# Neighbourhood bias: expanded on the chip from its table, by overlapping loads and a row-flip product

**Trace summary.** The page is one execution under the profiler, slowest core; times in us unless marked ns, Lnnn a source line. Parts: engine busy times, 40 slices in busy tenths (PEclk is TensorE's granted clock), DMA queues, the critical chain, the costliest instruction groups (busy, mean ns, idle before and its releaser), DMA issues.

```text
span 2093.5 us, 30142 instructions
## 1 busy us (share of the span) xinstructions
PE 2016.0 (96%) x10678; PEld 1646.4 (79%) x10678; DVE 859.4 (41%) x1320; ACT 672.1 (32%) x1063; POOL 937.9 (45%) x423
## 2 busy tenths in 40 slices
PE   4899999999999999999999999999999899989998
PEld 2677777887667888878877887788778777989998
DVE  5323123438763124633123345322334775574313
ACT  3222222234453223421222243222223444444333
POOL 2244434453112443344434344444434433867886
PEclk7999999999999999999999999999999999999999
DMA  8354665243112333444455235534533522655564
GB/s 288 126 189 134 215 202 168 69 107 120 45 41 60 90 100 91 131 160 150 121 161 167 71 114 162 181 108 141 170 112 93 145 76 66 180 151 151 165 181 127
DMA packets 436977, 278.89 MB, mean 133 GB/s; under 512 B 25219, under 2 KB 398461, under 8 KB 436653
## 3 DMA queue, kind: packets, MB, share of 16 engines
q1 hardware_dynamic: 401868, 206.79, 33.5%
q10 hardware_dynamic: 34944, 71.05, 9.6%
q0 software_dynamic: 96, 0.16, 0.0%
HBM read 276.92 MB, written 1.05 MB: 133 GB/s over the span
## 4 chain that ended last, share of the span: by engine, by line
PE 82%; issue 7%; DVE 5%; POOL 4%; DMA 1%; ACT 1%; ACTq 0%; POOLq 0%; SPq 0%; DVEq 0%
PE bank L1194 25%; PE bank L1195 24%; PE bank L1196 24%; POOL w_lo L421 4%; PE bank L1264 3%; DVE u_lo L866 1%; PE bank L1515 1%; PE bank L1450 1%; PE bank L1272 1%; PE bank L1497 1%; DVE tmp L853 1%; DMA tok_rows<-in_ctx 0%; PE bank L1397 0%; DMA dft_tok<-in_c_dft_tok 0%; DVE rstd L1024 0%
## 5 line engine op out<-in xcount | busy, mean ns | idle before, releaser
L421 POOL TENSOR_TENSOR w_lo<-w_raw,w_hi 128x1024 fp32r<-128x1024 f32 (+2 forms) x412 | 935.3, 2285 | 1143.1 <-ACT w_hi L453 1143.1
L1194 PE MATMUL bank<-u_hi,w_hi 128*128 128x512 f32 (+1 forms) x2016 | 739.5, 367 | 23.8 <-DVE u_lo L866 20.9
L1195 PE MATMUL bank<-u_lo,w_hi 128*128 128x512 f32 (+1 forms) x2016 | 725.8, 360 | 0.0
L1196 PE MATMUL bank<-u_hi,w_lo 128*128 128x512 f32 (+1 forms) x2016 | 725.1, 360 | 0.0
L1194 PEld LDWEIGHTS bank<-u_hi,w_hi 128*128 128x128 f32 x2016 | 385.1, 191 | 105.7 <-issue 41.4
L453 ACT ACTIVATE w_hi<-w_raw 128x1024 fp32r<-128x1024 f32 (+2 forms) x412 | 385.6, 968 | 172.5 <-PE bank L1196 167.1
L1196 PEld LDWEIGHTS bank<-u_hi,w_lo 128*128 128x128 f32 x2016 | 384.7, 191 | 57.5
L1195 PEld LDWEIGHTS bank<-u_lo,w_hi 128*128 128x128 f32 x2016 | 385.3, 191 | 54.9 <-issue 1.4
L911 DVE TENSOR_TENSOR hf<-bank,sg 128x512 f32<-128x512 f32 (+1 forms) x85 | 53.2, 626 | 579.7 <-ACT sg L548 579.7
L1194 PE MATMUL bank<-h_hi,w_hi 128*128 128x512 f32 (+1 forms) x704 | 257.3, 366 | 3.6 <-DVE x L895 3.1
L548 ACT ACTIVATE sg<-bank 128x512 f32<-128x512 f32 (+1 forms) x85 | 46.3, 545 | 653.0 <-PE bank L1196 652.8
(11 more groups left out here) (149 smaller groups left out, 1594.7 us busy)
## 6 DMA issues: line engine op xcount, KB each, us to landing
w_raw<-in_ffn_w_in SPq DMA_DIRECT2D x176, 512.0 KB, 3.8
mod_w<-in_mod_w ACTq DMA_DIRECT2D x64, 1024.0 KB, 7.3
w_raw<-in_w_in SPq DMA_DIRECT2D x68, 512.0 KB, 3.7
w_raw<-in_ffn_w_out SPq DMA_DIRECT2D x64, 384.0 KB, 3.4
w_raw<-in_ffn_w_out SPq DMA_DIRECT2D x64, 320.0 KB, 3.3
mod_first<-in_mod_w SPq DMA_DIRECT2D x4, 2048.0 KB, 14.1
w_raw<-in_w_o SPq DMA_DIRECT2D x16, 512.0 KB, 3.9
w_raw<-in_w_in SPq DMA_DIRECT2D x16, 256.0 KB, 3.8
```

Source lines behind the costliest of these rows:

```text
L421: pool.tensor_tensor(w_lo[:, slot, 0:n, :], w_raw[:, slot, 0:n, :], w_hi[:, slot, 0:n, :].bitcast(F32), ALU.subtract).then_inc(S("w_lo_rea ...
L1194: pe.matmul(dst, w_hi[:, slot, kk, :], hi_[:, ka, 0:n], start=start, stop=False)
L1195: pe.matmul(dst, w_hi[:, slot, kk, :], lo_[:, ka, 0:n], start=False, stop=False)
L1196: return pe.matmul(dst, w_lo[:, slot, kk, :], hi_[:, ka, 0:n], start=False, stop=stop)
```

**Old kernel.**

- time, median of 3 runs: 2095.26 us (2093.73 to 2095.34)
- the profiled execution: time / span: 2095.26 us / 2093.5 us
- TensorE busy (products): 2016.0 us, 96%
- VectorE busy: 859.4 us, 41%
- ScalarE busy: 672.1 us, 32%
- GpSimd busy: 937.9 us, 45%
- DMA: 278.89 MB in 436977 packets, mean 133 GB/s
- head stage and rounds of layer 0: about 486 to 645 us
- head stage and rounds of layer 1: about 1653 to 1765 us

**Reference program.**

```python
col = jnp.arange(GRID_W)                                   # GRID_W = 64
cs = jnp.clip(col - NA_WIN_W // 2, 0, GRID_W - NA_WIN_W)   # NA_WIN_W = 16
band = (col[None, :] >= cs[:, None]) & (col[None, :] < cs[:, None] + NA_WIN_W)
dc = jnp.clip(col[None, :] - col[:, None], -(NA_WIN_W - 1), NA_WIN_W - 1) + NA_WIN_W - 1
...
dr = rs + jnp.arange(kh) - r + NA_WIN_H - 1                # rs = 0, kh = 4 rows
bias = rpb[:, dr[:, None, None], dc[None, :, :]]           # rpb: (4 heads, 15, 31) per layer
s_loc = jnp.einsum("bqhd,bikhd->bhqik", q_row, k_blk) * scale + bias
s_loc = jnp.where(band[:, None, :], s_loc, -jnp.inf)
p = softmax(concatenate([s_loc, s_ctx]))
```

**Patch.** The expanded bias is no longer an input; the raw table `na_rpb` is. For each grid row r of the queries and each head, one load reads overlapping windows of the table: partition step 1 element, so that partition p holds the bias row of query column 63 - p. Each load is 64 partitions x 4 rows x 64 floats, 256 bytes in one piece, 64 KB in all; there are 16 per layer, issued by ScalarE in groups of 4, 6 and 6 inside the head stage. A product with a constant 128x128 matrix (`flip`, a new constant, loaded by GpSimd at the start) turns the partitions round, in four units per layer through bank 7, and VectorE evicts each result, adding the band mask, back over the bias tile. Entries outside the table's window hold neighbouring values, which the mask covers.

```diff
         g0, g1, g2 = (("gate", j) for j in range(3))
+        flips = [("flip", j) for j in range(4)]
         if l == DEPTH - 1:
-            return [([nk0], [nk1]), ([nq0], [nq1]), ([nv0], [("vt", 1)]), ([nv1], [("vt", 2)]), ([g0], []), ([g1], []), ([g2], [])]
-        return [([nk0], [nk1]), ([], []), ([nq0], []), ([], []), ([nq1], []), ([], []),
+            return [([nk0], [nk1, flips[0]]), ([nq0], [nq1, flips[1]]), ([nv0], [("vt", 1), flips[2]]),
+                    ([nv1], [("vt", 2), flips[3]]), ([g0], []), ([g1], []), ([g2], [])]
+        return [([nk0], [nk1, flips[0]]), ([], [flips[1]]), ([nq0], [flips[2]]), ([], [flips[3]]), ([nq1], []), ([], []),
                 ([nv0], [("vt", 1)]), ([nv1], [("vt", 2)]), ([g0], []), ([], []), ([g1], []), ([], []), ([g2], [])]
...
-        for dst, name in ((head_mean, "c_head_mean"), (rope_swap, "c_rope_swap"), (band, "c_band")):
+        for dst, name in ((head_mean, "c_head_mean"), (rope_swap, "c_rope_swap"), (flip, "c_flip"), (band, "c_band")):
             pool.dma_start(dst[:], t[name]).then_inc(const_loaded, 16)
...
             act.dma_start(rope_cs, t["c_rope"]).then_inc(S("rope_loaded"), 16)
-            act.dma_start(bias[:], t["na_bias"][l]).then_inc(S("bias_loaded"), 16)
             act.dma_start(dft_chan[:], t["c_dft_chan"]).then_inc(S("dft_loaded"), 16)
             act.dma_start(dft_tok[:], t["c_dft_tok"]).then_inc(S("dft_loaded"), 16)
+
+            def load_bias(r, h):
+                width = 2 * WIN_W - 1
+                first = ((l * NA_HEADS + h) * (2 * WIN_H - 1) + WIN_H - 1 - r) * width + WIN_W - GRID_W
+                src = bass.AP(tensor=t["na_rpb"].tensor, offset=first, ap=[[1, GRID_W], [width, ROWS], [1, GRID_W]])
+                p0 = (r % 2) * GRID_W
+                dst = bias[p0:p0 + GRID_W, r // 2, h, :].rearrange("p (i k) -> p i k", k=GRID_W)
+                act.dma_start(dst, src).then_inc(S("bias_loaded"), 16)
...
             square_head(2)
+            for b in range(4):
+                load_bias(b // NA_HEADS, b % NA_HEADS)
             root_head(1)
             hi_ahead(8)
             square_head(3)
+            for b in range(4, 10):
+                load_bias(b // NA_HEADS, b % NA_HEADS)
             root_head(2)
             hi_ahead(9)
             square_head(4)
+            for b in range(10, 16):
+                load_bias(b // NA_HEADS, b % NA_HEADS)
             root_head(3)
...
-            def mask_bias(j):
-                dve.wait_ge(S("bias_loaded"), 16 * (l + 1))
-                part = bias[:, j // 2, 2 * (j % 2):2 * (j % 2) + 2, :].rearrange("p h (i k) -> p (h i) k", k=GRID_W)
-                dve.tensor_tensor(part, part, band[:].unsqueeze(1).to_broadcast([P, 2 * ROWS, GRID_W]), ALU.add)\
-                   .then_inc(S("bias_ready"), 1)
+            def flip_kept(j):
+                dve.wait_ge(S("flipped"), 4 * l + j + 1)
+                dve.tensor_tensor(bias[:, j // 2, 2 * (j % 2):2 * (j % 2) + 2, :].rearrange("p h (i k) -> p (h i) k", k=GRID_W),
+                                  bank[:, 7, :].rearrange("p (i k) -> p i k", k=GRID_W),
+                                  band[:].unsqueeze(1).to_broadcast([P, 2 * ROWS, GRID_W]), ALU.add).then_inc(S("bias_ready"), 1)
...
-                if p < 4:
-                    mask_bias(p)
+                for kind, at in before + after:
+                    if kind == "flip":
+                        flip_kept(at)
...
-            pe.wait_ge(const_loaded, 16 * 3)
+            pe.wait_ge(const_loaded, 16 * 4)
...
                 if kind in ("head", "gate"):
                     pe.wait_ge(S("fill_copied"), 9 * l + 1 + fillers(l).index(bank7[at - 1]))
+                elif kind == "flip":
+                    pe.wait_ge(S("bias_ready"), 4 * l + j + 1)
...
+                elif kind == "flip":
+                    pe.wait_ge(S("bias_loaded"), 16 * ROWS * NA_HEADS * (l + 1))
+                    pe.matmul(bank[:, 7, :], flip[:], bias[:, at // 2, 2 * (at % 2):2 * (at % 2) + 2, :],
+                              start=True, stop=True).then_inc(S("flipped"), 1)
...
+    c["c_flip"] = np.kron(np.eye(2), np.eye(GRID_W)[::-1]).astype(f32)
...
-    feed["na_bias"] = bias_rows(a["na_rpb"])
```

More of the change, by code:

```diff
@@ L187, in build @@
     rope_swap = sb("rope_swap", [P, P])
+    flip = sb("flip", [P, P])
     vec = sb("vec", [P, DEPTH, V_ROWS])
@@ L1631, in constants @@
     return c
[L1634 to L1641, removed]
 def kernel(**inputs):
@@ L1649 @@
     a = {n: np.ascontiguousarray(inputs[n]) for n in IN_NAMES}
-    feed = {n: a[n] for n in ("mod_w", "ffn1_w_in", "ffn1_w_out", "w_in", "w_fourier", "w_gqa_out", "w_na_out", "w_o",
+    feed = {n: a[n] for n in ("mod_w", "ffn1_w_in", "ffn1_w_out", "w_in", "na_rpb", "w_fourier", "w_gqa_out", "w_na_out", "w_o",
                               "ffn2_w_in", "ffn2_w_out")}
     feed["x"], feed["ctx"] = a["x"][0], a["ctx"][0]
-    feed["na_bias"] = bias_rows(a["na_rpb"])
     packs = []
```

**Predicted.** TensorE was taken to bound both mixer stages, with VectorE nearly as full in the last layer. The terms 6.9 + 4.0 + 3.5 - 1.7 - 2.2 = +10.5 us gave 2106 us, range 2099 to 2114 us.

**Effect.** The kernel now needs 0.99% more time.

The changed kernel took 2114.31 us (median of 4 runs, 2110.66 to 2117.85) against 2094.49 us before (median of 4): ratio 1.0099, 95% interval 1.0087 to 1.0111. It is slower, as forecast, but by 19.8 us where 10.5 us were worked out, just above the range.

What follows compares the result with a forecast made beforehand.

Steps and rivals of the forecast that it cites:

- The load term: ScalarE's sixteen load issues per layer at 0.46 us: hidden in layer 0; 7.4 us in layer 1, 3.5 us reaching TensorE.
- Layer 0's longer units hide them: Layer 0: the sixteen load issues on ScalarE were to cost nothing, being covered by that layer's longer units.
- The flips: TensorE, both layers: eight fp32 flip products at 0.86 us, 6.9 us, plus 4.0 us of waits for bank 7.
- the wait on bank 7's eviction: TensorE: 0.8 us per flip directly following another bank 7 user, once in layer 0, four times in layer 1: 4.0 us.
- the 0.2 us of handover: TensorE at bank 7: an estimate added to the 0.60 us eviction, making each wait 0.8 us.
- the masking: VectorE: 2.16 us masking becomes an eviction of about 0.7 us; 1.5 us back in layer 0, perhaps 0.7 in layer 1.
- The table wait: Layer 1: TensorE's 1.88 us wait for the DFT table goes with the 1 MB load ahead; 1.7 us counted back.

**Why the prediction was wrong.**

The main cause of the slowdown is the order of ScalarE's program: sixteen load issues per layer stand ahead of the three roots on which VectorE's reciprocals wait. With the same loads moved behind those roots the kernel took 2099.32 us in place of 2114.31 us, and the kernel before took 2095.32 us beside it. The rest is the row-flip products: with these, but one 1 MB load per layer as before, the kernel took 2100.17 us.

**The load term was sized too small, in two ways.** The prediction took 0.46 us for an issue, that of the old 1 MB load, so 7.4 us per layer; it let layer 0 hide all of it and layer 1 pass on 3.5 us. An issue took 0.64 us (median), one of the 32 took 1.47 us, and the three groups took 2.70 + 4.78 + 3.95 = 11.4 us in layer 0 and 2.64 + 3.94 + 3.94 = 10.5 us in layer 1. The heads grew by 6.2 and 7.4 us.

**"Layer 0's longer units hide them" was the step that failed.** ScalarE was idle over half of that head before, but at another place. A square waits for VectorE's copy of the raw head; the root that follows it in ScalarE's program belongs to the head before and waits for TensorE's statistics of that one; VectorE's reciprocal waits for the root, and the next raw copy follows in VectorE's order: a loop through both engines. ScalarE in the kernel before, layer 0 and then layer 1 (start us, us, engine line op, shapes, idle before):

```profile
504.72 0.63 ACT L635 ACTIVATE sq<-qk 128x512 f32<-128x512 f32 x1 [5.11 <-DVE qk L1018]
506.28 0.69 ACT L641 ACTIVATE root<-bank,eps_col 128x512 f32<-128x512 f32 x1 [0.93 <-PE bank L1363]
...
513.02 0.63 ACT L635 ACTIVATE sq<-qk 128x512 f32<-128x512 f32 x1 [5.11 <-DVE qk L1018]
516.51 0.69 ACT L641 ACTIVATE root<-bank,eps_col 128x512 f32<-128x512 f32 x1 [2.86 <-PE bank L1363]
...
1664.78 0.47 ACT L641 ACTIVATE root<-bank,eps_col 128x256 f32<-128x256 f32 x1 [0.76 <-PE bank L1363]
```

Between square and root the kernel before had only 0, 0.93 and 2.86 us of slack in layer 0 (the roots' waits for the statistics) and 0.76, 0 and 0 us in layer 1. Issues less that slack are 7.6 and 9.8 us. Counted from the start of the head, the three roots came 3.1, 6.4 and 7.0 us later than before in layer 0 (0.8 us of it arose ahead of the first load) and 1.6, 5.3 and 9.0 us later in layer 1; behind the third root 0.8 and 1.5 us were made up, which leaves the 6.2 and 7.4 us. The room for the issues, 4.2 us or more at a time, lay behind each root, where ScalarE waited for the next raw copy or, behind the third, for a projection; there they cost nothing that the heads show (44.35 and 33.99 us against 44.59 and 34.88 us before). This could have been read from the trace of the kernel before: not how long ScalarE idles, but what ended each idle time and what waits behind it. A lower clock at the start of layer 1's head is not the cause: TensorE was granted 0.50 there (1.00 before), but the third square came 10.1 us after the head's start in both, and with the loads behind the roots the clock was 0.50 there too.

On issues the Trainium skill, "Perfetto Trace Analysis", section "DMA Instruction — HWDGE (DVE, Sync)", says that the sequencer is free for its next instruction only once it has had the descriptors made and its increments pushed, and that the data's way lies outside the profiled window. The trace agrees: a root ready to run stood 3.63 us behind six issues, while each of these loads took a median of 3.8 us to land. The Trainium skill, "DMA: Bandwidth & Descriptors", section "Issuing engines are not separate DMA queues", calls the sequencer's time for starting a load usually small beside the load itself. Here it was a sixth (0.64 of 3.8 us), and still set the end, since it stood sixteen times on a chain.

**The flips: size of the sum right in layer 1, wrong in layer 0.** The prediction took 0.86 us for a product and 0.8 us for the wait on bank 7's eviction, and in layer 1 gave 0.7 us back for masking, 5.9 us in all. A flip took 1.05 us of the chain and its wait 0.5 to 0.7 us, once in layer 0 and four times in layer 1 as counted (the 0.2 us of handover in the 0.8 us came from no row), and layer 1's rounds grew by 6.9 us. In layer 0 it expected 2.7 us more and the rounds became 1.5 us shorter: the flips went in, but the 2.16 us masking went out, and with it a 2.20 us wait of TensorE and the fall of its granted clock behind that wait. From one group of score products to the next, that stretch went from 9.95 to 6.42 us with a flip in it. The prediction gave 1.5 us back for the masking and saw nothing of the clock, although its half speed (0.50 from 564 to 568 us) stood in the trace. That the clock was a part of it is shown by the kernel with the loads alone, whose masking took the same 2.16 us and whose value products took 1.95 us at full clock in place of 3.68 us. Against that kernel's rounds (111.93 us), which kept the clock, the changed kernel's (113.25 us) are 1.3 us longer: without the clock's fall in the kernel before, the flips would have cost something in layer 0 too.

The masking read two tensors in SBUF, and its eight instances took 0.68 us (four, with GpSimd idle) or 1.84 to 2.42 us (four, the 2.16 us one among them, each begun while a split ran on GpSimd); the eviction that replaced it reads one from PSUM and took 0.68 to 0.69 us all eight times, four of them beside a split. The Trainium skill, "SBUF — State Buffer", section "Who interferes with whom", says that a VectorE instruction with two SBUF inputs contends with a GpSimd one that reads SBUF, and one with at most one SBUF input does not (outside VectorE's two-port modes). The trace agrees.

**The table wait was worth less than the 1.7 us counted.** The wait of 1.88 us for the DFT table is gone. What of it reached ScalarE was 0.76 us, the wait of the next root for TensorE's statistics, which stood right behind the table's products. Layer 1's head took 34.88 us before and 33.99 us with the small loads moved behind the roots. It took 33.97 us also in the kernel with the flips and a 1 MB load still ahead of the table; there TensorE, granted 0.56 and 0.59 of its clock in the head's first two 4 us windows, came to the table without a wait. So at most 0.9 us, from one execution each, can be put down to that wait, and no run shows that much to be its price.

The direction held, and so did the flips' mechanism in layer 1; the head stages made the miss, +13.6 us measured where 3.5 - 1.7 = 1.8 us were counted. That the sum came out as near as it did is partly luck: in the rounds it was too high, 8.7 us counted and 5.4 us measured.

**What to carry to other kernels.**

Before load issues go into a compute engine's queue, find for each place what the next instruction there would have waited for, and who waits for that instruction; put the issues where the engine waits for another engine, not between two links of a chain. Many small loads cost the issuer per load, not per byte: 16 issues at 0.64 us took the place of one at 0.46 us. When an operation leaves the critical chain, count the wait that it caused, and look at the granted clock behind that wait, not at its duration alone.

**What was not expected of the hardware.**

A load of 64 KB took ScalarE longer to issue (0.60 to 0.64 us, single ones up to 1.57 us) than one of 1 MB (0.46 us), and cutting its pieces from 256 to 64 changed that by 0.02 us. With the same instructions in the rounds, TensorE's clock fell behind the same 2.20 us wait in the kernel before (0.50) and stayed at 1.00 in the kernel with the small loads but no flips, which came to that place 5 us later: 1.73 us apart for sixteen products. Why it fell in the one and not in the other stays open.
